# GpSimd's last modulation: four groups in the down projection, four in the second mixer

**Trace summary.** How to read it: one execution, slowest core, us unless ns; L and a number is a source line. 1 busy time by engine, 2 the same in 40 slices (tenths; PEclk the granted TensorE clock), 3 DMA queues, 4 the chain that set the end, 5 groups by cost and what they waited for, 6 DMA issues and landing times.

```text
span 1413.6 us, 18274 instructions
## 1 busy us (share of the span) xinstructions
PE 1298.1 (92%) x6697; PEld 1091.0 (77%) x6698; DVE 904.4 (64%) x930; ACT 639.8 (45%) x621; POOL 396.7 (28%) x311
## 2 busy tenths in 40 slices
PE   5899996999999999879999989989999999999990
PEld 3568874888888788767787769778979798988970
DVE  4799777555444454457646466669685867789683
ACT  3482323432222212135533265646565656676561
POOL 1101000558888788870000016000000000000003
PEclk9899998999999999989999989999999999999995
DMA  9636434357888965541221069989777877999766
GB/s 338 208 116 194 163 112 148 104 151 228 271 255 239 254 182 172 170 166 60 90 90 60 4 222 251 310 282 352 257 261 265 258 254 257 343 359 372 264 215 197
DMA packets 220380, 300.11 MB, mean 212 GB/s; under 512 B 6492, under 2 KB 178788, under 8 KB 220340
## 3 DMA queue, kind: packets, MB, share of 16 engines
q1 hardware_dynamic: 198768, 222.31, 49.5%
q0 software_dynamic: 21152, 77.14, 17.4%
q10 hardware_dynamic: 420, 0.13, 0.0%
HBM read 272.27 MB, written 27.28 MB: 212 GB/s over the span
## 4 chain that ended last, share of the span: by engine, by line
PE 76%; issue 6%; POOL 5%; DVE 5%; ACT 4%; DMA 3%; POOLq 0%; DVEq 0%; ACTq 0%; SPq 0%
PE banks L1785 18%; PE banks L1787 17%; PE banks L1786 17%; PE banks L2131 11%; PE banks L2133 4%; POOL mod_buf L555 2%; PE banks L2154 2%; PE banks L2155 2%; DMA e_raw<-in_exp_w 2%; POOL mod_buf L556 1%; PE banks L1819 1%; DVE e_lo L1544 1%; ACT e_hi L967 1%; ACT w_hi L721 1%; DMA picked<-y_sorted,slots_i 1%
## 5 line engine op out<-in xcount | busy, mean ns | idle before, releaser
L1544 DVE TENSOR_TENSOR e_lo<-e_raw,e_hi 128x3072 fp32r<-128x3072 f32 (+1 forms) x99 | 305.7, 3094 | 77.4 <-ACT e_hi L967 77.0
L1785 PE MATMUL banks<-h_hi,w_hi 128*128 128x512 f32 x672 | 269.3, 401 | 11.4 <-DVE h_lo L1234 11.1
L967 ACT ACTIVATE e_hi<-e_raw 128x3072 fp32r<-128x3072 f32 (+1 forms) x99 | 251.6, 2559 | 31.4 <-PE banks L2155 17.6
L1786 PE MATMUL banks<-h_lo,w_hi 128*128 128x512 f32 x672 | 265.3, 395 | 0.0
L1787 PE MATMUL banks<-h_hi,w_lo 128*128 128x512 f32 x672 | 265.1, 395 | 0.0
L1113 DVE TENSOR_TENSOR w_lo<-raw,w_hi 128x2048 fp32r<-128x2048 f32 (+1 forms) x66 | 177.8, 2694 | 125.6 <-ACT w_hi L721 123.9
L2131 PE MATMUL banks<-ht,e_hi 128*128 128x320 f32 x880 | 226.5, 345 | 2.2 <-DVE ht L1746 1.3
L2133 PE MATMUL banks<-ht,e_lo 128*128 128x160 f32 x880 | 207.4, 236 | 0.0
L721 ACT ACTIVATE w_hi<-raw 128x2048 fp32r<-128x2048 f32 (+1 forms) x66 | 117.4, 1779 | 165.1 <-PE banks L1787 165.0
L2133 PEld LDWEIGHTS banks<-ht,e_lo 128*128 128x128 f32 x880 | 167.9, 191 | 0.1
L2131 PEld LDWEIGHTS banks<-ht,e_hi 128*128 128x128 f32 x880 | 164.9, 187 | 3.5 <-DVEq L1738 1.7
(11 more groups left out here) (279 smaller groups left out, 2064.3 us busy)
## 6 DMA issues: line engine op xcount, KB each, us to landing
e_raw<-in_exp_w SPq DMA_DIRECT2D x68, 1536.0 KB, 8.1
mod_buf<-in_ffn_mod_w POOLq DMA_DIRECT2D x32, 768.0 KB, 5.4
raw<-in_dense_w SPq DMA_DIRECT2D x44, 512.0 KB, 5.3
raw<-in_w_in SPq DMA_DIRECT2D x20, 1024.0 KB, 5.3
e_raw<-in_exp_w SPq DMA_DIRECT2D x16, 1280.0 KB, 6.7
e_raw<-in_exp_w SPq DMA_DIRECT2D x16, 1024.0 KB, 7.9
mod_buf<-in_mix_mod_w POOLq DMA_DIRECT2D x20, 768.0 KB, 7.9
raw<-in_dense_w SPq DMA_DIRECT2D x16, 704.0 KB, 4.7
```

The costliest lines, as they stand in the source:

```text
L967: nc.scalar.activation(e_hi[:, j % HIS, 0:E_SIZE[j]], e_raw[:, j % RAWS, 0:E_SIZE[j]], ACT.Copy).then_inc(e_hi_done, 1)
L1544: nc.vector.tensor_tensor(e_lo[:, j % RAWS, 0:E_SIZE[j]], e_raw[:, j % RAWS, 0:E_SIZE[j]], e_hi[:, j % HIS, 0:E_SIZE[j]].bitcast(F32), ALU ...
L1785: nc.tensor.matmul(ps, hi, x_hi, start=start, stop=False)
L1786: nc.tensor.matmul(ps, hi, x_lo, start=False, stop=False)
```

**Starting point.**

- time, median of 3 runs: 1414.03 us (1413.02 to 1416.07)
- the profiled execution's own time: 1415.27 us
- its span: 1413.6 us
- TensorE busy: 1298.1 us, 92% of the span
- VectorE busy: 904.4 us, 64%
- ScalarE busy: 639.8 us, 45%
- GpSimd busy: 396.7 us, 28%
- chain that ended last: TensorE 76%, issue 6%, GpSimd 5%, VectorE 5%, ScalarE 4%, DMA 3%
- down part, 494.00 to 623.80 us: TensorE, GpSimd busy: 123.62 us, 116.50 us

**Computes.**

```python
def adaln(c, w_mod, b_mod):
    m = jax.nn.silu(c) @ w_mod + b_mod
    shift, scale, gate = jnp.split(m, 3, axis=-1)
    return shift[:, None, :], scale[:, None, :], gate[:, None, :]

for l in range(DEPTH):
    shift, scale, gate = adaln(c, mix_mod_w[l], mix_mod_b[l])
    h = rms_norm(x, mix_norm[l]) * (1.0 + scale) + shift
    x = x + gate * hybrid_mixer(h, ...)
    shift, scale, gate = adaln(c, ffn_mod_w[l], ffn_mod_b[l])
    h = rms_norm(x, ffn_norm[l]) * (1.0 + scale) + shift
    if l % 2 == 0:
        f = swiglu(h, dense_w1[j], dense_w3[j], dense_w2[j])
    else:
        f = moe_swiglu(h, router_w[j], router_b[j], exp_w1[j], exp_w3[j], exp_w2[j])
    x = x + gate * f
return rms_norm(x, final_norm)
```

**Change tried.** GpSimd makes the first four groups of the last modulation, then clears and loads the gate weights, and then makes the other four. TensorE turns the first four at the end of every second step of the down part, and the others in the second mixer, behind its units 2, 4, 6 and 7 of the input projection (numbered from 0). VectorE's reductions follow, and the semaphore counts are moved accordingly.

```diff
@@ constants
     MIX_SUMS = [3, 4, 5, 6, 8]
+    LAST_SUMS = [2, 4, 6, 7]
@@ GpSimd
             mod_groups(1, FIRST, MG)
             mod_groups(2, 0, MG)
-            mod_groups(3, 0, MG)
+            mod_groups(3, 0, MG // 2)
             gate_loads(1)
+            mod_groups(3, MG // 2, MG)
@@ VectorE
             def mod_finish(m):
                 if m:
-                    dve.wait_ge(mod_summed, (8, 26, 26)[m - 1])
+                    dve.wait_ge(mod_summed, (8, 18, 26)[m - 1])
...
             def gate_finish(m):
-                dve.wait_ge(mod_summed, (2, 10, 26, 26)[m])
+                dve.wait_ge(mod_summed, (2, 10, 18, 26)[m])
...
                 def reduce_behind(u):
-                    if l == 0:
+                    if l == 0 and u in MIX_SUMS:
                         mod_reduce(MIX_SUMS.index(u))
+                    if l == 1 and u in LAST_SUMS:
+                        mod_reduce(22 + LAST_SUMS.index(u))
...
                 mod_halves(2)
+                reduce_behind(2)
                 split(u0 + 5)
...
                 split(u0 + 9)
+                reduce_behind(7)
                 y_lru(3)
...
             with dve.Fori(0, K // 2 - 1) as mm:
                 for i in range(2):
                     down(mm * 2 + i, i, U_DOWN + 2 * i + 2)
-                    mod_reduce(mm * 2 + (18 + i))
+                    if i:
+                        mod_reduce(mm + 18)
             for i in range(2):
                 down(K - 2 + i, i, U_DOWN + DOWN_U - 2 + 2 * i, 2 - i)
-                mod_reduce(K - 2 + (18 + i))
+                if i:
+                    mod_reduce(K // 2 - 1 + 18)
@@ TensorE
                 def group_sums(half):
                     for j in range(J):
                         pe.wait_ge(ysq_done, y0 + J * half + j + 1)
-                        if j == 3 and l == 0:
-                            pe.wait_ge(mod_summed, 4 + half)
+                        if j == 3 and (l == 0 or half == 0):
+                            pe.wait_ge(mod_summed, 26 if l else 4 + half)
...
                     if l == 0 and u in MIX_SUMS:
                         mix_turn(MIX_SUMS.index(u))
+                    if l == 1 and u in LAST_SUMS:
+                        mod_turn(22 + LAST_SUMS.index(u))
...
                         last.then_inc(gemm_done, 2)
-                    mod_turn(mm * 2 + (18 + i))
+                    if i:
+                        mod_turn(mm + 18)
```

**Estimate beforehand.** The prediction took TensorE to bound the down part, except for later steps' waits for GpSimd. Minus 5.3, plus 0.5 and plus 8 gave 3.2 us over 1414.0: 1417.2 us, range 1410.5 to 1422.

**Outcome.** Run time went up by 0.65%.

| | kernel before | changed kernel |
|---|---|---|
| median of 7 runs each | 1416.07 us | 1424.77 us |
| lowest to highest | 1413.02 to 1420.27 | 1423.21 to 1428.96 |
| span of the profiled execution | 1413.6 us | 1423.2 us |
| GpSimd busy | 396.7 us | 395.7 us |
| VectorE busy | 904.4 us | 921.7 us |

The changed kernel is slower: ratio 1.0065, 95% interval 1.0049 to 1.0081, which is 7 to 11.5 us. The forecast was 1417.2 us, 3.2 us slower.

The account below looks back on a forecast made before the run.

Parts of the forecast that it names:

- The exclusion of VectorE and GpSimd in the norm: Norm behind the down part: VectorE's root copy and low halves wait for GpSimd operations, mixer's products 7 to 11 us late; plus 8.
- The gain in the down part: Down part's later steps: three waits of turns for GpSimd's last addition go with one group for two steps; minus 5.3 us.
- The reduction ahead of the last gated product: Mixer's recurrence: the reduction placed there lies on the path to the group sums; plus 0.5 us.
- the turns do cancel between down part and mixer: Four turns leave the down part and four enter the mixer, which cancels; no new wait expected in the mixer.
- The rival that was named: Norm: VectorE mostly slips in between GpSimd's operations, loss under 2 us, time 1410.5 us; faster by over 0.2% given 0.17.

**Why the forecast missed.**

The forecast said slower by 3.2 us, to 1417.2 us, in a range up to 1422; measured were 8.7 us (1424.77 against 1416.07 us; ratio 1.0065, 1.0049 to 1.0081), and 11.4 us in a second measurement on another chip. The direction was right, the size was not, and the larger part of the loss came from where the forecast put nothing.

**The main cause is that the expert loop stands 23 instructions further back in TensorE's instruction stream, and the forecast had no term for it.** The step that failed: it added up the down part, the norm and the mixer and took all behind them as unchanged, without a reason. The change takes turns out of a loop body and writes four new ones out in the mixer, so TensorE's stream grows from 6634 to 6657 instructions and the backward branch of the expert loop moves from instruction 6630 to 6653. With this the queue that brings instructions carried 43 packets instead of 25, and TensorE stood still at two trip boundaries, 2.56 and 3.67 us, with about 4 us at the lower clock level (1.2 of 2.4 GHz) behind each. From the first to the eighth store of a trip's result the experts took 456.7 instead of 447.9 us: 8.8 us.

That a shift of the stream alone does this was shown from both sides. The kernel before with 23 idle semaphore increments ahead of the expert loop, which put the branch at 6653 and changed nothing else, had the 43 packets, gaps of 3.12 and 3.69 us, and 458.4 us from first to eighth store; its ratio to the kernel before is 1.0091 (1.0066 to 1.0116). The changed kernel with 233 increments ahead of everything, which put the branch at 6886, 256 behind its place in the kernel before, had 26 packets, neither gap, and 447.7 us.

The Trainium skill, "Runtime: NRT & Kernel Launch", section "Instruction fetch mechanics", says that a stream is fetched in blocks of 16 KiB or 256 instructions. The traces agree in what they can show: 0.41 MB in 25 packets is 16.4 KB each, 6634 instructions are 25.9 blocks of 256, and moving the loop by one whole block against the kernel before brought its times back. By the same section TensorE's buffer holds 2048 instructions; a loop of some 1600 that runs eight times on 25 packets in all fits that. The section also says that a taken branch whose target isn't in the current window of two pages (such blocks) has to fetch it and stalls. For this loop the measurement decides otherwise: its backward branch goes back six blocks, and the kernel before ran it eight times on those 25 packets.

What stays open: counted in such blocks the loop ran from 19.6 to 25.9 before and from 19.7 to 25.99 after, so its end now stands close to a block's end, and the natural guess is that fetching one block further drops one from the loop's head. The runs do not tell the loop's place from the length of the whole stream, which moved with it: 26 blocks are 6656 instructions, so with 6657 one single instruction lies in a block behind the branch's own, while with 6634 and 6890 the branch stands in the stream's last block. Either can be what counts. No run shows which blocks were fetched when, nor why two boundaries stall: both come behind a trip that takes the loop's second branch, whose code is last in the loop, but the third such boundary has no gap.

**The exclusion of VectorE and GpSimd in the norm: mechanism right, size too small.** The forecast took 8 us, from a range of 7 to 11; the norm took 6.9 us more and the mixer's first two units 6.1 us more, together 13.0 us (11.5 us in two more traces with the same programs for VectorE and GpSimd, 44.4 us against 32.8). With GpSimd held back by one wait until the norm's last low half was made, this stretch took 32.8 us instead of 45.8, as before the change, and the time fell by 12.8 us (1423.55 to 1410.79 us). The gate weights' loads stayed where they were, so they are not the cause. The copy of the root took 3.55 us instead of 0.43, the first low half 3.85 us instead of 0.69, so TensorE's wait for the first low half grew from 2.78 to 6.55 us. The missing part is above all the units: TensorE stopped once more for 2.82 us on a low half when it had already started, and the mean granted clock of that stretch fell from 0.90 to 0.80 (0.84 in the two other traces). One detail came out otherwise: the forecast had GpSimd's multiplication start 0.3 us ahead of the copy, and it started 0.50 us behind it (617.96 and 617.46 us); the copy was held all the same. The copy has one input, so the exclusion is wider than the two operands in SBUF by which the forecast told it.

The Trainium skill, "SBUF — State Buffer", section "Who interferes with whom", says that a VectorE instruction with two SBUF inputs contends with a GpSimd instruction that reads SBUF, and of VectorE's two-port mode that whoever issues first gets the pair of ports that the two engines share for the whole instruction. The trace agrees on the contention: each long VectorE operation ends just behind a GpSimd one, and the scaling with an input in PSUM kept 0.69 us between them. It doesn't bear out the order by its recorded starts, since the copy of 0.43 us would have ended at 617.89, before the multiplication of 617.96 began; why it was held is open. The load issues that ran then (616.72 to 617.95 us) are not it, since beside the same issues the copy took 0.43 us in the kernel before.

**The gain in the down part: right in kind, too small.** The forecast took the three waits for GpSimd, 5.3 us. The stage became 7.97 us shorter (10.8 us against a second trace of the kernel before). A turn that had waited also let the steps' products restart late: the three affected steps took 52.39 us (555.06 to 607.45) where three undisturbed ones, at 15.33 us each, take 45.99, so 6.4 us. The four turns that left are the rest, about 0.4 us each: in the changed kernel a step with a turn took 15.33 us and one without 14.96.

**The reduction ahead of the last gated product: no cost to be seen.** The forecast gave it 0.5 us. From the second pair of gate products to the last wait for the squares, the mixer took 88.08 us against 88.19 before, with four more turns in it, which the clock hides: the kernel before ran at 0.98 of full clock there, the changed one at 1.00. In two other traces with the same mixer code the clock was 0.98 too, and the stretch took 89.7 and 89.8 us: 1.5 us more, which is the four turns and nothing else. So the turns do cancel between down part and mixer, as forecast. What made the rest of the mixer 1.7 us shorter is the clock, which the forecast didn't have.

So the terms were -5.3, +0.5 and +8 against measured -8.0, about 0 (with the turns and the clock -1.7) and +13.0. That the sum up to the mixer's end came out at 3.3 us against 3.2 was luck: two errors of 2.7 and 5 us and the clock's gain cancelled, which would have made a wrong sum look right had the experts stayed as they were. The rival that was named, that VectorE slips in between GpSimd's operations and the time ends at 1410.5 us, did not happen. No run has both remedies, GpSimd's wait and a stream of another length; an estimate from the stages is about 7.6 us less than the kernel before, 309.0 against 316.6 us up to the mixer's end with the experts at their old length.

**What to carry to other kernels.**

Count the static instructions that a change adds or takes ahead of a long hardware loop with branches, and look at the packets of the instruction queue in both profiles before any stage is explained: a step from 25 to 43 went with 8 to 11 us more here in code that nobody had touched. Work that is moved to GpSimd must be placed by what VectorE does at that moment; a single wait, until the low halves of the norm are made, was worth 12.8 us. Compare traces stage by stage to the very end, and take two traces of each kernel before a difference of 3 us in a stage is explained. See to it that an experiment's filler is in the built program.

**What the runs showed of the hardware.**

- TensorE's expert stage took 447.7 to 448.1 us (first to eighth store; branch at instruction 6630 or 6886) or 456.1 to 458.4 us (branch at 6653) in eight traces; nothing lay between.
- A gap of 2.1 to 3.7 us on TensorE was followed by about 4 us at the lower clock level (5 to 6 us in the kernel with 23 increments), so that it cost 1.3 to 1.8 times its length: the boundary at 988.85 us lost 2.56 us by the gap and 3.9 us by the stores around it (75.05 against 71.15 us).
- 233 idle semaphore increments at the head of TensorE's program put its first product at 37.35 instead of 12.63 us and the down part 23.9 us later than in the changed kernel; 23 in a wait of 4 us cost nothing.
- Like waits did not always bring the clock down. Behind the 1.91 us wait at the second pair of gate products the granted clock fell in the kernel before (products at 0.43 us pitch from 677.92 to 680.48 us) and in two other traces of the changed mixer, not in the changed kernel's first trace. Behind the 2.06 us wait for the squares it fell in all three traces of the mixer as it was (45.8 us to the mixer's last update, clock 0.96) and in none of the five of the changed mixer (44.2 to 44.3 us, clock 1.00).
